# Low part of streamed weights converted at other points: in the second block's top-k attention and in three output projections

## What was changed

In the selected attention VectorE converts the low part for s = 2 and s = 4 in step i = 0, where it did so in i = 1. In the output tiles (`act_out`, `dve_out`) ScalarE's conversion stands right behind the copy of tiles 1, 3 and 5, ahead of the high part of x, and for tile 7 behind the high part, ahead of the square; VectorE's stands right behind the addition of tiles 1, 3 and 5, and stays behind the low part for tile 7. No instruction is added or taken away. A condition on n in `act_raw` goes too; it was true for every caller.

```diff
@@ act_raw
         def act_raw(act, n, k):
 
-            if n > 0:
-                act.wait_ge(x_ready, KT * ((0, 0, 3, 4)[n]) + k + 1)
+            act.wait_ge(x_ready, KT * ((0, 0, 3, 4)[n]) + k + 1)
             nc.scalar.activation(hhi[:, k, :], xT[:, k, :], ACT.Copy, scale=gain(n, k)).then_inc(xg_hi, 1)
+
+        def act_square(act, n, k):
+
             if k >= 3:
                 act.wait_ge(sq_acc, 7 * n + k - 2)
             nc.scalar.activation(squares(n, k), xT[:, k, :], ACT.Square).then_inc(sq_ready, 1)
@@ act_out
             for n in range(KT):
                 act.wait_ge(mm_done, t0 + n + 1)
                 nc.scalar.activation(dst[:, n, :], pp[(par0 + n) % 2][:, :], ACT.Copy).then_inc(evac, 1)
+                if n in (1, 3, 5):
+                    act_next(act, name, l, c0 + n // 2, (slot0 + n // 2) % 2)
                 act_raw(act, norm, n)
-                if n % 2 == 1:
-                    act_next(act, name, l, c0 + n // 2, (slot0 + n // 2) % 2)
+                if n == 7:
+                    act_next(act, name, l, c0 + 3, (slot0 + 3) % 2)
+                act_square(act, norm, n)
@@ dve_out
             for n in range(KT):
                 dve_add_x(dve, src, n, t0 + n)
+                if n in (1, 3, 5):
+                    dve_conv(dve, c0 + n // 2 + 2, (slot0 + n // 2) % 2)
                 dve_raw(dve, norm, n)
-                if n % 2 == 1:
-                    dve_conv(dve, c0 + n // 2 + 2, (slot0 + n // 2) % 2)
+                if n == 7:
+                    dve_conv(dve, c0 + 5, (slot0 + 3) % 2)
@@ dve_layer, selected attention
-                    if s in (1, 3) and i == 2 or s in (2, 4) and i == 1:
+                    if s in (1, 3) and i == 2 or s in (2, 4) and i == 0:
                         if s == 1:
                             dve.wait_ge(w_lo, c0 + 2)
                         dve_conv(dve, c0 + s + 1, (slot0 + s - 1) % 2)
```

## The program it belongs to

```python
def first_block(x, ...):
    h = rms_norm(x, mix_norm_g)
    ...                                        # projections, pooling mixer, sparse attention
    x = x + (gate_pool * y_pool + gate_nsa * y_nsa) @ w_out          # output tiles "wout"
    h = rms_norm(x, ffn_norm_g)
    gate_pre, val = jnp.split(h @ w_up, 2, axis=-1)
    x = x + (jax.nn.silu(causal_dwconv(gate_pre, conv_w, conv_b)) * val) @ w_down   # "down0", "down1", "down2"
    return x

def second_block(x, ...):
    for l in range(2):
        h = _rms(x, norm_g[l])
        ...
        y_b = _dsa(bq, bk, bv, iq, ik, iw, ...) * jax.nn.silu(bz)    # attention over top-k selected keys, 4 heads
        y_c = _diff(cq, ck, cv, ...) * jax.nn.silu(cz)               # its projections cq, ck, cv: h @ w_in
        ...
        x = x + merged @ w_out[l]                                    # output tiles "wout2"
    return x
```

## Where the time went without the edit

| what | value |
|---|---|
| median of 3 runs | 1994.56 us (1994.5 to 1996.79) |
| profiled execution: own time, span | 1996.76 us, 1995.0 us |
| TensorE matmul busy | 1956.8 us (98%) |
| VectorE, ScalarE, GpSimd busy | 1181.6 us (59%), 904.0 us (45%), 355.8 us (18%) |
| mean granted TensorE clock | 0.994 |
| low-part conversion on VectorE | 125 times, mean 2331 ns |
| high-part conversion on ScalarE | 151 times, mean 1909 ns |
| TensorE waits that a low part on VectorE ended | 12.5 us, 9 times, longest 2.0 us |

### One profiled run, no edit

How to read it: one execution, slowest core, us unless ns; L and a number is a source line. 1 busy time by engine, 2 the same in 40 slices (tenths; PEclk the granted TensorE clock), 3 DMA queues, 4 the chain that set the end, 5 groups by cost and what they waited for, 6 DMA issues and landing times.

```text
span 1995.0 us, 25358 instructions
## 1 busy us (share of the span) xinstructions
PE 1956.8 (98%) x9771; PEld 1587.5 (80%) x9771; DVE 1181.6 (59%) x1869; ACT 904.0 (45%) x1410; POOL 355.8 (18%) x190
## 2 busy tenths in 40 slices
PE   7999999999999999999999999999999999999999
PEld 6977777788888887788877788887788878788787
DVE  6775565477453557588445655455689536565543
ACT  5454555544232345433444544445543444545432
POOL 1020002312021121345020100221235111010211
PEclk9999999999999999999999999999999999999999
DMA  5221111322322233222122113223122112122321
GB/s 205 85 90 43 43 64 64 127 104 86 105 84 105 85 111 143 67 102 87 62 85 85 43 68 146 85 85 148 64 88 103 64 64 105 43 80 77 122 100 69
DMA packets 25446, 178.86 MB, mean 90 GB/s; under 512 B 2944, under 2 KB 3584, under 8 KB 4864
## 3 DMA queue, kind: packets, MB, share of 16 engines
q1 hardware_dynamic: 23616, 164.24, 22.8%
q10 hardware_dynamic: 1728, 13.24, 1.7%
HBM read 171.18 MB, written 6.29 MB: 89 GB/s over the span
## 4 chain that ended last, share of the span: by engine, by line
PE 91%; DVE 4%; ACT 3%; DMA 1%; DVEq 0%; issue 0%; POOL 0%; SPq 0%; ACTq 0%
PE pp L263 25%; PE pp L265 24%; PE pp L264 24%; PE po L264 3%; PE po L263 3%; PE po L265 3%; DVE wlo L257 2%; ACT whi L252 1%; PE pt L981 1%; PE ps L664 1%; PE ps L1056 1%; PE ps L1007 1%; PE pt L711 1%; PE po L957 1%; DVE xT L855 1%; DMA wraw<-weights 1%
## 5 line engine op out<-in xcount | busy, mean ns | idle before, releaser
L263 PE MATMUL pp<-hhi,whi 128*128 128x512 f32 (+2 forms) x1096 | 444.0, 405 | 7.5 <-DVE wlo L257 4.0
L257 DVE TENSOR_TENSOR wlo<-wraw,whi 128x2048 fp32r<-128x2048 f32 x125 | 291.4, 2331 | 246.5 <-ACT whi L252 245.7
L265 PE MATMUL pp<-hhi,wlo 128*128 128x512 f32 (+2 forms) x1096 | 430.9, 393 | 0.0
L264 PE MATMUL pp<-hlo,whi 128*128 128x512 f32 (+2 forms) x1096 | 430.2, 393 | 0.0
L252 ACT ACTIVATE whi<-wraw 128x2048 fp32r<-128x2048 f32 x151 | 288.2, 1909 | 54.1 <-PE pp L265 51.9
L263 PE MATMUL pp<-split,whi 128*128 128x512 f32 x624 | 244.7, 392 | 4.3 <-POOL split L2469 1.3
L263 PEld LDWEIGHTS pp<-hhi,whi 128*128 128x128 f32 (+2 forms) x1096 | 207.3, 189 | 50.7 <-DVE wlo L257 4.6
L265 PEld LDWEIGHTS pp<-hhi,wlo 128*128 128x128 f32 (+2 forms) x1096 | 206.7, 189 | 46.1
L264 PE MATMUL pp<-split,whi 128*128 128x512 f32 x624 | 242.9, 389 | 0.0
L265 PE MATMUL pp<-split,wlo 128*128 128x512 f32 x624 | 242.8, 389 | 0.0
L264 PEld LDWEIGHTS pp<-hlo,whi 128*128 128x128 f32 (+2 forms) x1096 | 207.7, 190 | 39.5
(11 more groups left out here) (377 smaller groups left out, 2744.4 us busy)
## 6 DMA issues: line engine op xcount, KB each, us to landing
wraw<-weights SPq DMA_DIRECT2D x152, 1024.0 KB, 4.8
out_t<-xT ACTq DMA_DIRECT2D x4, 1024.0 KB, 3.9
xT<-out_t ACTq DMA_DIRECT2D x2, 2048.0 KB, 8.8
xT<-x_t SPq DMA_DIRECT2D x4, 512.0 KB, 7.3
work<-cmp_w ACTq DMA_DIRECT2D x1, 2048.0 KB, 7.4
xT<-x_t ACTq DMA_DIRECT2D x1, 2048.0 KB, 8.4
out_t<-xT SPq DMA_DIRECT2D x4, 512.0 KB, 2.6
work<-small ACTq DMA_DIRECT2D x3, 128.0 KB, 3.3
```

Of the source, the lines that this page charges most:

```text
L257: nc.vector.tensor_tensor(wlo[:, slot, :], wraw[:, slot, :], whi[:, slot, :].bitcast(F32), ALU.subtract).then_inc(w_lo, 1)
L263: nc.tensor.matmul(out_ap, ah, bh, start=start, stop=False)
L264: nc.tensor.matmul(out_ap, ah, bl, start=False, stop=False)
L265: return nc.tensor.matmul(out_ap, al, bh, start=False, stop=stop)
```

## Expected

TensorE was taken to bound the kernel. The terms, 11.4 (attention) + 3.2 (down2 and behind it) - 1.1 (behind wout) = 13.5 us, less 1 for returning waits, gave 1982 us, range 1978 to 1988.

## Timing with the edit

The edit hardly moved the run time (-0.18%).

The changed kernel takes 1991.41 us (median of 14 runs, 1989.11 to 1994.49) against 1994.86 us before (14 runs): ratio 0.9982, 95% interval 0.9975 to 0.999. That is 3.45 us faster, 0.18%, where some 12.5 had been forecast as the likeliest, and it lies outside the forecast range of 1978 to 1988 us. The profiled executions have spans of 1988.6 us and 1995.0 us; 3.1 us of that difference lie in the first 33 us, where the execution of before ran at the lower granted clock for a while.

The account below looks back on a forecast made before the run.

Parts of the forecast that it names:

- TensorE bounds the kernel: Whole kernel: the change pays only where TensorE stands still for a low part.
- Both waits of each attention layer: Selected attention: TensorE's 1.69 and 1.97 us waits for low parts vanish; 1.9 and 2.3 us with the stream's restart.
- the halved clock behind the second: Behind the second attention wait: some eleven instructions 0.43 us apart instead of 0.23 cost another 1.5 us a layer.
- The cost in slack: Selected attention, step 1: a row maximum and an exponential come about 2 us later, which has slack.
- The moved conversions in down2: down2 chunk starts: conversions end 2.7 us sooner, against three TensorE waits, two of them 0.77 us; gives 2.4 us.
- the restart of the stream: TensorE's restart after a wait, counted as won; with it the attention waits count 1.9 and 2.3 us.
- the moves between tiles: wout and wout2: TensorE never waits between chunks, so nothing is won there.
- The order at tile 7: Ends of output sections: last square 1.8 us later; TensorE stands about 1.1 us behind wout, effects cancel behind wout2.
- The 1.63 us wait for the low part behind down2: Behind the down2 section: about 0.8 us won at this wait.
- the rival: Attention and output sections: late maximum delays moved units, late square costs 2 us and halved clock; about 1998 us; slower 0.02.
- late maxima that hold up the attention: Selected attention, step 1: the late maximum delays scores and transposes in every moved unit; part of the about 1998 us case.
- waits that return elsewhere: Whole kernel: 1 us taken off the 13.5 us sum for what returns as other waits.

## Review

### Why the prediction missed

**Main cause.** The change wins what was forecast in the attention and gives most of it back where each output section ends. There ScalarE now takes the square of the last tile (tile 7) behind a weight conversion, GpSimd's last sum of squares comes later and takes longer, and TensorE waits for it three times, 9.6 us in all. That order alone, put into the kernel before, made it 10.3 us slower (2004.52 against 1994.2 us). With the change whole and only that order put back, the kernel took 1982.97 us instead of 1991.41.

**TensorE bounds the kernel, and only its waits for low parts can be won: right.** It had 12.5 us of such waits in 9 pieces; the changed kernel has none left in its list of waits.

**Both waits of each attention layer vanish, with the halved clock behind the second, 11.4 us: right.** The changed kernel won 1.95 and 3.85 us in layer 0 and 1.97 and 3.82 in layer 1, 11.6 in all. With only the attention's conversions moved, the kernel took 1984.03 us, 10.2 us less than before. Of the slower clock the size was right, 1.5 us a layer, but not its working: eleven matmuls 0.43 us apart instead of 0.23 would be 2.2 us. The trace of before has four such steps there, and then shorter matmuls 0.32 apart. The cost in slack was judged rightly: in layer 0 a row maximum and an exponential came 1.8 us later, and no TensorE start behind them did.

**The moved conversions in down2, 2.4 us: right in mechanism, too large by two fifths.** Measured 1.69. The three waits were 0.36, 0.77 and 0.77 us, 1.9 in all, and all three are gone. The forecast also counted the restart of the stream as won, and part of it stays: at each chunk start the first matmul still begins 0.40 to 0.44 us behind the one before it, instead of 0.23. In wout and wout2 the moves between tiles did nothing, as forecast.

**The order at tile 7: here the step failed.** The prediction moved the last square by the 1.8 us of the conversion, which is what the trace shows, and kept GpSimd's sum at its 1.3 us. It thus found 1.1 us lost behind wout, 0.8 won behind down2, nothing behind wout2: 0.3 us lost in all. Measured were 4.39, 2.86 and 2.73 us lost, 10.0 in all. The 1.63 us wait for the low part behind down2 did go, but a wait of 3.50 us for the sum took its place. Two terms were missing:

- *The sum is held up by VectorE.* The late square puts GpSimd's addition beside VectorE's conversion of 2.29 us, and it takes 2.77 us instead of 1.29. With VectorE's conversion put behind the sum, it took 1.26 us, and the kernel 1987.62 us. The trace of before already held this very case, in the second block: a GpSimd multiplication of the same size took 3.34 us where it began behind VectorE's conversion, and the next one took 1.28.

```profile
1268.43 2.54 DVE L257 TENSOR_TENSOR wlo<-wraw,whi 128x2048 fp32r<-128x2048 f32 x1
...
1268.78 3.34 POOL L1809 TENSOR_TENSOR work<-work 128x512 f32<-128x512 f32 x1
...
1272.08 1.28 POOL L1809 TENSOR_TENSOR work<-work 128x512 f32<-128x512 f32 x1
```

  It also had the sign of it in the other direction. VectorE's additions to x took 0.69 us alone and 1.48 beside GpSimd's sum:

```profile
742.72 0.69 DVE L855 TENSOR_TENSOR xT<-xT,work 128x512 f32<-128x512 f32 x1
...
744.85 1.28 POOL L445 TENSOR_TENSOR work<-work 128x512 f32<-128x512 f32 x1 [4.71 <-ACT work L428]
...
745.20 1.48 DVE L855 TENSOR_TENSOR xT<-xT,work 128x512 f32<-128x512 f32 x1 [0.25 <-ACT work L837]
```

  The addition that began second ended 0.55 us after the first was done (746.13 to 746.68), near its own 0.69. GpSimd's multiplication ended 1.15 us after the conversion was done, and its sum in the changed kernel 1.1 us after, both near their own 1.3. So in these rows the one that started later stood nearly still until the other was done. The Trainium skill, page "SBUF — State Buffer", section "Who interferes with whom", says that a VectorE instruction with two SBUF inputs contends with a GpSimd instruction that reads SBUF, that the shared port pair is an exclusive lock, and that issue order decides who blocks. The rows of this case agree, in both directions.

- *The wait brings the lower clock.* Behind wout, TensorE ran at the upper level before; behind the new wait of 2.54 us the granted clock averaged 0.74 over 6.6 us, and this cost an estimated 1.6 of the 4.39 us. The estimate is what is left beside the wait of 2.54 and 0.25 for the restart: with the wait cut to 1.04 us the clock stayed up and the loss was 1.29. Behind down2 and wout2 the clock fell before the change as well, but now it falls already ahead of the eight short sums, which take 1.87 us there instead of 1.05. The waits alone make 1.6 us of the loss behind down2 (3.50 less the 0.23 and 1.63 of before), and the kernel before with the late square alone lost 1.54 there, with a low-clock stretch no longer than before. The rest of the 2.86 goes with the longer stretch.

The prediction named the right danger as its way to the other side, a late square that costs 2 us and a halved clock behind each section, at some 1998 us in all. That half of the rival came true and was about right in size. Its other half, late maxima that hold up the attention, did not, so the gain in the attention stayed and the kernel still came out a little faster. The forecast gave the danger too little weight, and its range left no room for it.

**The arithmetic.** 11.6 and 1.7 us won, 10.0 us lost: 3.3 us, and the times say 3.45. The forecast had 11.4 and 2.4 won and 0.3 lost, and 1 us taken off for waits that return elsewhere.

### What to carry to other kernels

Where an instruction moves behind another on one engine, look at what its consumer will then run beside: here a GpSimd addition that began inside VectorE's conversion ended nearly its own length after the conversion's end (1.1 us, with 1.29 of its own). Rows of the kernel before that show one form at two lengths (0.69 and 1.48 us, 1.28 and 3.34 us) are the sign, and such a form on the new path is priced from the other's end. Moving a conversion off TensorE's path was worth its wait plus the slow stretch behind it. The last reduction that feeds a norm was on that path too, and with its square ahead of the conversion the kernel was 8.4 us faster than with it behind (1982.97 against 1991.41).

### What the runs showed of the hardware that was not expected

The length of a low-clock stretch differed between executions behind one and the same wait. Behind down2 the code and the waits of the attention-only kernel are those of before (0.22 us for the sum, 1.63 us for the low part), and TensorE still lost 1.07 us more there. The windows of the attention-only kernel at that place:

```profile
766.00:770.00 4.00, 2.66 (x6) 2.17 (x7) 2.05 (x6) 3.87 (x6) 0.00 (x0) 0.52 0.33 100
770.00:774.00 4.00, 4.00 (x13) 3.14 (x12) 2.97 (x3) 0.69 (x1) 0.00 (x0) 0.63 0.39 162
774.00:777.00 3.00, 3.00 (x19) 2.64 (x18) 0.63 (x2) 0.60 (x1) 0.00 (x0) 1.00 0.92 303
```

Its matmuls came 0.43 us apart for 12 instructions behind the wait, against 7 in the kernel before. So a single profile places a loss behind such a wait only to about 1.3 us (1.07 us were seen here, and 1.27 behind wout2 with the square put back first, both with the waits of before), and of the 2.86 and 2.73 us lost behind down2 and wout2 a part of that size may be this. In the six kernels profiled, the stretch behind these two sections was the longer one in five of six places with the late square, and in two of six without it. How much of it the late square brings is not shown by so few. The 4.4 us behind wout came out alike in two kernels, 4.39 and 4.43.
